# Eight PLE tiles moved from the stretch before the first expert into the first two expert blocks

### Which function is being tuned?

```python
x = x + merged @ lw['w_out']
hf = rmsnorm(x, lw['g_ffn'])
x = x + moe(hf, w_router, b_router, w_gu, b_gu, w_down, b_down)   # top 4 of 32 experts
x = x + jax.nn.sigmoid(rmsnorm(x, lw['g_ple']) @ lw['w_ple_gate']) * (ple @ lw['w_ple'])
```

### What does the change do?

The PLE tiles leave the stretch before the first expert. In each of the first two expert blocks four tiles are computed, two after the first half product and two after the third, in PSUM banks 6 and 7, which the transposes of a block also use. ScalarE copies two before the block's sigmoid and two after it.

```diff
@@ -690,31 +690,21 @@
                 last = mm(PS[ROWS[b], 6, b:b + 1], lt[:, 0, t0:t0 + nt], ones[:, 0:1], start=True, stop=True)
             last.then_inc(S.ss_sum, 1)
 
-            pe.wait_ge(S.wpl_in, 32)
-
             def ple(m):
 
-                bank = (3, 4, 5, 6, 2, 3, 4, 2)[m]
-                if m == 2:
-                    pe.wait_ge(S.rp_ev, 1)
-                if m == 3:
-                    pe.wait_ge(S.rms_ok, 2)
-                if m >= 4:
-                    pe.wait_ge(S.pl_ev, (0, 1, 2, 5)[m - 4])
+                pe.wait_ge(S.wpl_in, 32)
+                if m >= 2:
+                    pe.wait_ge(S.pl_ev, m - 1)
                 for k in range(2):
-                    last = mm(PS[:, bank, 0:T], wpl[:, k, m * P:(m + 1) * P], pT[:, k, :], start=(k == 0), stop=(k == 1))
+                    last = mm(PS[:, 6 + m % 2, 0:T], wpl[:, k, m * P:(m + 1) * P], pT[:, k, :], start=(k == 0), stop=(k == 1))
                 last.then_inc(S.pl_mm, 1)
 
             pe.wait_ge(S.wo_ev, KT)
-            ple(0)
             pe.wait_ge(S.rp_ev, 1)
             for b, (t0, nt) in enumerate(BLK):
                 last = mm(PS[ROWS[b], 7, b * E:(b + 1) * E], rparts[:, t0:t0 + nt], cst[:, C_STACK:C_STACK + E],
                           start=True, stop=True)
             last.then_inc(S.lg_mm, 1)
-            for m in range(1, 4):
-                ple(m)
-
             pe.wait_ge(S.oh_ready, 1)
             o = PS[:, 7, 0:3 * E].rearrange("p (b e) -> p b e", b=3)
             mm(o, tri, route, start=True, stop=False)
@@ -802,18 +792,26 @@
                     pe.wait_ge(S.y_ev, n)
                     pe.wait_ge(S.goT_ok, n)
                 between(0)
+                if isinstance(n, int) and n < 2:
+                    ple(4 * n)
+                    ple(4 * n + 1)
                 pe.wait_ge(S.w1, 16 * (n + 1))
                 half_product(0, xgT, 1).then_inc(S.g1_mm, 1)
                 between(1)
                 pe.wait_ge(S.w2, 16 * (n + 1))
                 half_product(1, xgT, 2).then_inc(S.u0_mm, 1)
                 between(2)
+                if isinstance(n, int) and n < 2:
+                    ple(4 * n + 2)
+                    ple(4 * n + 3)
                 pe.wait_ge(S.w3, 16 * (n + 1))
                 half_product(1, xgT, 3).then_inc(S.u1_mm, 1)
                 between(3)
                 if following:
                     rows(n + 1)
                 pe.wait_ge(S.hid_ok, n + 1)
+                if isinstance(n, int) and n < 2:
+                    pe.wait_ge(S.pl_ev, 4 * n + 4)
                 transposes(7, hm).then_inc(S.h_tr, 1)
                 if following:
                     rows_T(n + 1)
@@ -833,20 +831,14 @@
                 for j in range(4):
                     spread(n, j)
 
-            ple(4)
             pe.wait_ge(S.hrow_ok, 3)
-            pe.wait_ge(S.pl_ev, 3)
             rows(0)
-            ple(5)
             pe.wait_ge(S.rt_ready, 1)
             rows_T(0)
-            ple(6)
             pe.wait_ge(S.gates_ok, 1)
             for b, (t0, nt) in enumerate(BLK):
                 last = nc.tensor.transpose(PS[0:E, 7, t0:t0 + nt], gate[ROWS[b], b, :], ident[ROWS[b], ROWS[b]])
             last.then_inc(S.gT_mm, 1)
-            ple(7)
-            pe.wait_ge(S.pl_ev, KT)
             pe.wait_ge(S.gT_ok, 1)
             pe.wait_ge(S.bdn_in, 16)
             block_(0)
@@ -1016,7 +1008,7 @@
 
             def ple_copy(m):
                 act.wait_ge(S.pl_mm, m + 1)
-                A(plT[:, m, :], PS[:, (3, 4, 5, 6, 2, 3, 4, 2)[m], 0:T], ACT.Copy).then_inc(S.pl_ev, 1)
+                A(plT[:, m, :], PS[:, 6 + m % 2, 0:T], ACT.Copy).then_inc(S.pl_ev, 1)
 
             rows_half(0)
             act.wait_ge(S.rp_mm, 1)
@@ -1030,11 +1022,8 @@
             act.wait_ge(S.ht_ev, 6)
             for b in range(3):
                 A(hrow[ROWS[b], b, :], hrow[ROWS[b], b, :], ACT.Copy, scale=rstd3[ROWS[b], b:b + 1]).then_inc(S.hrow_ok, 1)
-            for m in range(4):
-                ple_copy(m)
             act.wait_ge(S.rt_exp, 1)
             A(ge[:, :, :], ge[:, :, :], ACT.Exp).then_inc(S.rt_exp, 1)
-            ple_copy(4)
 
 
             def tiles(bank):
@@ -1049,8 +1038,15 @@
                 A(xgT, tiles(6), ACT.Copy).then_inc(S.xT_ok, 1)
 
             def block_(n, following=True):
+                early = isinstance(n, int) and n < 2
+                if early:
+                    ple_copy(4 * n)
+                    ple_copy(4 * n + 1)
                 act.wait_ge(S.gmin, n + 1)
                 A(ss_, sg, ACT.Sigmoid, scale=ALPHA).then_inc(S.sig, 1)
+                if early:
+                    ple_copy(4 * n + 2)
+                    ple_copy(4 * n + 3)
                 if following:
                     rows_copy(n + 1)
                 act.wait_ge(S.h_tr, n + 1)
@@ -1061,13 +1057,12 @@
                 A(gpickT, PS[:, 5, 0:T], ACT.Copy).then_inc(S.goT_ok, 1)
 
             rows_copy(0)
-            ple_copy(5)
             rows_T_copy(0)
-            ple_copy(6)
             act.wait_ge(S.gT_mm, 1)
             A(gateT, PS[0:E, 7, 0:T], ACT.Copy).then_inc(S.gT_ok, 1)
-            ple_copy(7)
-            with act.Fori(0, E - 1) as e:
+            block_(0)
+            block_(1)
+            with act.Fori(2, E - 1) as e:
                 block_(e)
             block_(E - 1, following=False)
             act.wait_ge(S.cnt_ready, 1)
```

### Where does the old version spend its time?

How to read it: one execution, slowest core, us unless ns; L and a number is a source line. 1 busy time by engine, 2 the same in 40 slices (tenths; PEclk the granted TensorE clock), 3 DMA queues, 4 the chain that set the end, 5 groups by cost and what they waited for, 6 DMA issues and landing times.

```text
span 1495.8 us, 17207 instructions
## 1 busy us (share of the span) xinstructions
PE 1403.3 (94%) x6990; PEld 704.0 (47%) x6990; DVE 420.1 (28%) x599; ACT 229.5 (15%) x383; POOL 18.5 (1%) x31
## 2 busy tenths in 40 slices
PE   7999996978899999999999999999999999999958
PEld 5887885864677433333333333333333333333327
DVE  2014944072313322222212221222122222212223
ACT  1113110241401311111111111111111111111001
POOL 0000000020000000000000000000000000000000
PEclk9999998998799999999999999999999999999979
DMA  9688899468663699999999999999999999999920
GB/s 381 270 334 280 297 338 367 163 215 248 268 250 120 269 394 429 429 428 428 428 429 428 430 427 428 428 429 427 429 428 428 430 428 429 428 428 428 425 109 30
DMA packets 42743, 530.37 MB, mean 355 GB/s; under 512 B 5981, under 2 KB 6125, under 8 KB 14261
## 3 DMA queue, kind: packets, MB, share of 16 engines
q1 hardware_dynamic: 39664, 470.69, 76.0%
q10 hardware_dynamic: 1685, 54.43, 9.6%
q0 software_dynamic: 1360, 4.76, 1.4%
HBM read 525.10 MB, written 58.38 MB: 390 GB/s over the span
## 4 chain that ended last, share of the span: by engine, by line
PE 71%; DMA 21%; DVE 3%; issue 2%; ACT 2%; SPq 1%; another core or an unknown queue 0%; DVEq 0%; ACTq 0%
PE PS L737 33%; DMA Zb<-in_b_gu 17%; PE PS L486 13%; DMA ring<-in_win 4%; PE PS L777 3%; PE PS L644 3%; PE PS L751 2%; PE PS L763 2%; PE PS L674 2%; PE PS L877 2%; PE PS L743 2%; PE PS L625 1%; ACT Zb L1045 1%; PE PS L497 1%; PE PS L529 1%
## 5 line engine op out<-in xcount | busy, mean ns | idle before, releaser
L737 PE MATMUL PS<-ring,Zb 128*64 128x512 f32 x3072 | 694.2, 601 | 0.9 <-ACT Zb L1019 0.5
L737 PEld LDWEIGHTS PS<-ring,Zb 128*64 128x64 f32 x3072 | 210.6, 138 | 405.2 <-issue 403.6
L486 PE MATMUL PS<-hT,ring 128*128 128x264 f32 x1024 | 233.7, 392 | 11.5 <-DMA ring<-in_win 11.5
L486 PEld LDWEIGHTS PS<-hT,ring 128*128 128x128 f32 x1024 | 197.8, 193 | 47.0 <-issue 12.3
L1364 DVE TENSOR_TENSOR xc<-xc,PS 128x528 f32<-128x528 f32 x132 | 92.5, 701 | 164.5 <-PE PS L777 153.9
L1392 DVE COPY Zb<-PS 128x512 f32<-128x512 f32 x32 | 22.1, 691 | 351.8 <-PE PS L737 351.8
L777 PE MATMUL PS<-Zb 64*128 64x264 f32 x512 | 92.2, 437 | 3.2 <-DVE xc L1364 2.4
L777 PEld LDWEIGHTS PS<-Zb 64*128 64x128 f32 x512 | 38.7, 185 | 105.9 <-issue 100.6
L1053 ACT ACTIVATE Zb<-Zb 128x512 f32<-128x512 f32 x32 | 20.2, 630 | 438.4 <-DVE Zb L1374 438.4
L1045 ACT ACTIVATE Zb<-PS 128x512 f32<-128x512 f32 x32 | 19.1, 597 | 350.2 <-PE PS L765 350.2
L751 PE MATMUL PS<-Zb 128*64 128x512 f32 x256 | 62.0, 605 | 0.0
(11 more groups left out here) (231 smaller groups left out, 898.3 us busy)
## 6 DMA issues: line engine op xcount, KB each, us to landing
ring<-in_wmoe SPq DMA_DIRECT2D x192, 2048.0 KB, 19.2
ring<-in_win SPq DMA_DIRECT2D x17, 2048.0 KB, 14.9
out_kvs<-in_cache ACTq DMA_DIRECT2D x8, 4032.0 KB, 25.1
out_kvs<-in_cache ACTq DMA_DIRECT2D x8, 1984.0 KB, 12.9
ring<-in_kt SPq DMA_DIRECT2D x2, 2048.0 KB, 14.5
ring<-in_cache SPq DMA_DIRECT2D x2, 2048.0 KB, 9.8
ring<-in_w_br_lru SPq DMA_DIRECT2D x2, 2048.0 KB, 20.3
ring<-in_w_out SPq DMA_DIRECT2D x2, 2048.0 KB, 16.0
```

The source lines that it names most:

```text
L486: last = mm(PS[:, t, 0:T], w[:, k, t * P:(t + 1) * P], hT[:, k, :], start=(k == 0), stop=(k == KT - 1))
L737: last = mm(PS[CAP * h:CAP * (h + 1), bank, :], src[:, k, f:f + CAP], w[:, k, h * CH:(h + 1) * CH], start=(slot == 4 and k == 0), stop=(sl ...
```

### How fast was the old version?

| what | value |
|---|---|
| time, median of 3 runs | 1489.69 us (1489.04 to 1493.76) |
| profiled execution, own time and span | 1497.59 us, 1495.8 us |
| TensorE matmul busy | 1403.3 us, 94% of the span |
| rate of transfers, page's 40 slices, slices 13 to 17 (37.4 us each) | 269, 394, 429, 429, 428 GB/s |
| the same, slices 36 to 38 | 428, 425, 109 GB/s |
| TensorE busy, 530 to 560 us and 560 to 590 us | 29.82 of 30.00 us each |
| transfers in the same stretches | 423 and 428 GB/s |

### What happened to the run time?

Slower: a run takes 0.51% more time than it did.

| | before | after |
|---|---|---|
| time, median of 10 runs | 1490.78 us (1488.62 to 1495.14) | 1498.78 us (1495.43 to 1502.21) |
| ratio after / before | | 1.0051 (95% interval 1.0036 to 1.0066) |
| profiled execution, span | 1495.8 us | 1493.6 us |
| TensorE matmul busy | 1403.3 us | 1398.4 us |
| ScalarE busy | 229.5 us | 191.7 us |

The kernel is slower by 0.51%, which is 7.6 us of 1490.78 us. The two spans stand the other way round. They are single executions, and they differ long before the changed code: the first work after w_out, the router's product (L685 in both), starts at 481.55 us before and at 471.70 us after. The text of the kernel is the same up to there. So the two traces have to be laid on top of each other at that point.

A forecast was written before the change was run, and what follows sets the result against it. TensorE and the routing chain bound the time up to the first expert, weight transfers from about 526 to 1420 us. Terms -2.8 + 1.7 + 7.6 - 1.0 = +5.5 us gave 1495.2 us, range 1490.8 to 1498.8 us.

The forecast's parts named there:

- Earlier start of the first expert: Before the first expert, taking the eight PLE tiles out was claimed to start it 2.8 us earlier.
- The lower clock after TensorE's idle stretch in the top-4 search: On the gathers and the first product, a lower clock after about 4 us idle was put at 1.7 us lost.
- TensorE's time for the tiles: In the first two expert blocks, the eight tiles fill no gap and add about 7.6 us.
- What the queue had in hand: In the first two expert blocks, slack in the weight transfer queue was estimated to take 1 us off the loss.
- The way to the other side: At the second block, queue several microseconds in hand and clock holding: only the earlier start is left, about 1486.9 us.

The follow-up runs named there:

- with both: The changed kernel with three unread products in the top-4 search and the PLE tiles in the blocks of experts 16 and 17; 1490.08 us, ratio to before 0.9977.

### Why was the prediction right?

Forecast was a slowdown of 5.5 us, to 1495.2 us, in a range that ended at 1498.8 us; measured were 7.6 us and 1498.78 us. The direction and the mechanism were right. That the time still lies in the range is luck: it is 0.02 us from its end, and the kernel before, 1489.69 us by the three runs known then, had a median of 1490.78 us in ten.

The main cause is the one that was named: the eight PLE tiles take 7.92 us of TensorE's time in the first two expert blocks, slots of the weight ring come free that much later, the transfer queue runs short in the first block and empty once more in the second (52 and 295 GB/s at 552.5 to 557.5 us, where the kernel before, after its only dip, stays at 380 GB/s or more up to 600 us), and a queue that then moves 428 GB/s to the end can't make up for it. Counted from the router's product, a common point of the two traces ahead of the changed code, the transfers were 7.6 us behind after 90 us and 7.9 us after 900 us. With the same tiles in the blocks of experts 16 and 17 the ratio to before was 0.9987 instead of 1.0051. With eight unread products added to the first two blocks of the kernel before, and nothing else, the work after the experts began 7.8 us later.

Point by point, by the traces laid on top of each other at the router's product:

- Earlier start of the first expert, since the tiles no longer stand before it, forecast 2.8 us. With three unread products put into the emptied stretch and the clock held it was 2.83 us (17.55 to 14.72 us). In the changed kernel itself only 0.46 us were left, since the clock took the rest.
- The lower clock after TensorE's idle stretch in the top-4 search, forecast 1.7 us. In the profiled execution it was 3.94 us: 2.37 us in the ranks and the first gather and 1.57 us in the first half product. This is the term that was most mis-sized. It was taken from one fall of the clock after one idle stretch; here there were two within 16 us, with a granted clock of 0.50 and 0.57. The repeated runs don't resolve it: with the emptied stretch filled the ratio was 1.0037 (1.0020 to 1.0053), against 1.0051 (1.0036 to 1.0066).
- TensorE's time for the tiles, forecast 7.6 us. It was 4 x 1.98 = 7.92 us, since TensorE was busy there for 21.82 of 22 us and the tiles filled no gap.
- What the queue had in hand, forecast 1.0 us. By the bytes moved 900 us from the router it was 1.1 us: the work in the third expert block was 9.01 us late and the queue 7.9 us behind. It was 1.2 us with the products added to the kernel before (7.90 and 6.7 us) and 1.1 us with the stretch filled (5.07 and 4.0 us). Behind the last expert the delays were 8.85, 7.79 and 4.36 us, and so mostly nearer to those of the third block than to the queue's. With the tiles in blocks 16 and 17 the delay grew on the way too, from 0.39 to 1.29 us, so a difference at the end of one execution is good to about 1 us.
- Not forecast at all: the wait before the last product was 1.1 us shorter after the change (6.45 against 7.54 us). With it, and with the 0.2 us by which the delay shrank between the third block and the end, the sum is -2.83 + 3.94 + 7.92 - 0.2 - 1.1 = 7.7 us, against 7.65 us in the spans from the router and 7.6 us by the ratio.

The way to the other side, a queue with several microseconds in hand by the second block, did not occur; by expert 16 TensorE waited for the queue instead, and there the tiles cost 0.9 us at most.

The Trainium skill, page "TensorE: Matmul & The Clock Gate", section "Part 1: The HAM clock gate", says that how many matmuls run at the low clock as a kernel starts differs between runs of one kernel. The traces show the like in the middle of a kernel: the same TensorE code up to the first expert, with three products as filling, held a clock of 1.00 in one execution and fell to 0.50 in another.

### What carries over to other kernels?

Work that is moved out of a stretch bound by a chain of small steps, into a loop bound by transfers, is free only where it displaces waits for the transfers. In this kernel the ring of slots had about 1 us in hand in its first blocks: there nearly every microsecond of compute delayed the release of a slot and so every transfer behind it, while the same work in the middle of the loop displaced waits. Before moving filling work, see in the rate of the transfers by small slices where the queue last ran empty, and in the waits where TensorE begins to wait for the queue. Right behind the last dip is too early: the four tiles of the second block stood there, and they made a dip of their own. Blocks 16 and 17, where TensorE already waited, were late enough; the blocks between were not tried. And count the filling's other use, since a TensorE that waits through a search may come out of it at the lower clock.

### What did the runs show of the hardware?

- The wait before the last product, which the chain calls "issue" since it finds no releaser for it, was between 3.01 and 7.54 us in six kernels that differ only in code ahead of it: 7.54 before, 6.45 in the change, 6.97 with the filling, 5.46 with late tiles, 5.32 with both, 3.01 with the products added. It lies behind the branches that skip the blocks for overfull experts. It shifts a comparison of two kernels by several microseconds: the added products cost 7.8 us in the experts and 3.9 us in the time.
- The traces point to a cause of that wait, though no run tests it. From the last spread on TensorE stands idle for 13.90 us before, 12.81 us after and 9.37 us with the products added, and in that time the core's queues move nothing but instructions: one packet of 8 KB and, mostly 3 to 4 us apart, packets of 16 KB, three with the products added and four in each of the other five kernels. In all six the last product starts 1.47 to 1.50 us after the last of these packets has landed (before: landed at 1454.19 us, start at 1455.69 us).
- The Trainium skill, page "Runtime: NRT & Kernel Launch", section "Instruction fetch mechanics", says that a taken branch to a target outside the fetched window waits for the fetch of that page. The packets in the traces fit that; for which engine they are the profile doesn't say.
- The same code reached the router's product at 471.70 us in one execution and at 481.55 us in another. From 380 to 400 us the granted clock read 0.66 and 0.59 in the slower one, 0.83 and 1.00 in the other. Spans of single executions of this kernel can't be compared without a common point.
